# Key/value stage begun by row tile, its compression and query chunks reordered, last outputs by row tile

### What is the reference?

```python
def per_layer_embedding(h, p_i, g, w_gate, w_emb):
    gate = jax.nn.sigmoid(rmsnorm(h, g) @ w_gate)
    return h + gate * (p_i @ w_emb)

def compress_blocks(a, pe, w1, w2):
    ...
    blocks = (blocks + pe).reshape(b, g, n_cmp, CMP_LEN * d)
    return jax.nn.gelu(blocks @ w1) @ w2

def nsa_shared_kv(h, g_kv, w_kv, pe_k, w1_k, w2_k, pe_v, w1_v, w2_v):
    proj = rmsnorm(h, g_kv) @ w_kv
    parts = proj.reshape(b, t, 6, NSA_GROUPS, NSA_DK).transpose(2, 0, 3, 1, 4)
    kc, vc, ks, vs, kw, vw = parts[0], parts[1], parts[2], parts[3], parts[4], parts[5]
    k_cmp = compress_blocks(kc, pe_k, w1_k, w2_k)
    v_cmp = compress_blocks(vc, pe_v, w1_v, w2_v)
    ...

def nsa_layer(h, g_norm, w_in, w_out, k_cmp, v_cmp, k_sel, v_sel, k_win, v_win):
    proj = rmsnorm(h, g_norm) @ w_in
    q, gate, bgate = jnp.split(proj, [q_w, q_w + NSA_W], axis=-1)
    ...

# the end of the second block
        mix_out = merged @ w_out[i]
        x = layer_norm(DEEPNORM_ALPHA * x + mix_out + ple, ln_g[i], ln_b[i])
```

### What does the change do?

- Each embedding weight is one chunk of 256x1024 used by two blocks, instead of two chunks of 256x512.
- The key/value stage's transposes go by row tile: tile 0 after the first embedding half, tile 1 after the first chunk of selected values (`vs`) for tile 0. The values' four pieces are (chunk 0, tile 0), (chunk 1, tile 0), (chunk 0, tile 1), (chunk 1, tile 1), and stand before the keys; operands are written four k tiles of one row tile at a time (`rows_hi`, `rows_lo`).
- Lookahead at the second gate half there is two chunks instead of three; the lent split buffer is lent from `ks` chunk 1 on, not from `kc` chunk 0.
- Chunks of the compression move: two of the keys' run together, the values' last one stands between the two halves of `nsa_q0`. `nsa_g0` is cut around `nsa_b` and `vcmp`.
- Splitting and copying of keys takes two groups in one instruction.
- The last chunk of the output product goes by row tile; GpSimd and ScalarE finish one half of row tile 0, VectorE the other half and tile 1.

```diff
@@ half()
-        self.opened = 1 - part
+        self.opened += 1 - 2 * part
@@ slots()
-            n = SPLIT_SLOTS - 1 if lent_from <= c < lent_to else SPLIT_SLOTS
+            n = SPLIT_SLOTS - 1 if lent_from <= c + 1 <= lent_to else SPLIT_SLOTS
             i = min(range(n), key=lambda j: -1 if last_in[j] is None else last_in[j])
+            if c == lent_from:
+                i = SPLIT_SLOTS - 1
@@ build()
-    plan.slots(plan.chunk_no[("kc", 0)], plan.upto[("T", NG - 1, 1, HPG - 1)] + AHEAD)
+    plan.slots(plan.chunk_no[("ks", 1)], plan.upto[("T", NG - 1, 1, HPG - 1)] + AHEAD)
@@ weight_blocks()
-            std(f"emb{n}_{i}", src, i * HALF, 2, "nat", "P", kper=2)
+            plan.block(f"emb{n}_{i}", [((f"emb{n}", 0), src.rearrange("(k p) n -> p k n", p=P), range(2), D,
+                                        i * HALF, HALF, i == 1)], "nat", "P")
@@ tensor_order()
     r("emb1_0")
+    norm("kv", (0, 1))
     r("emb1_1")
-
-    norm("kv")
+    plan.half("vs", 0, 0, True)
+    norm("kv", (2, 3))
+    plan.half("vs", 1, 0, True)
+    plan.half("vs", 0, 1, True)
+    plan.half("vs", 1, 1, True)
     r("kc")
     r("vc")
     r("ks", [0])
     r("cmp_k", [0])
     r("ks", [1])
-    r("cmp_k", [1])
+    r("cmp_k", [1, 2])
     r("kw", [0])
-    r("cmp_k", [2, 3])
+    r("cmp_k", [3])
     r("kw", [1])
-    r("vs", [0])
+    r("vw", [0])
     m("hidT", 0)
     r("cmp_v", [0])
-    r("vs", [1])
-    r("cmp_v", [1])
+    r("vw", [1])
+    r("cmp_v", [1, 2])
     m("kcmp")
-    r("vw", [0])
-    r("cmp_v", [2, 3])
-    r("vw", [1])
-    r("nsa_q0")
+    r("nsa_q0", [0])
+    r("cmp_v", [3])
+    r("nsa_q0", [1])
     m("hidT", 1)
+    r("nsa_g0", [0])
     r("nsa_b")
     m("vcmp")
+    r("nsa_g0", [1])
     m("bgT")
-    r("nsa_g0")
...
     r("wo1", [0])
-    r("wo0", [1])
-    r("wo1", [1])
+    for part in range(MT):
+        plan.half("wo0", 1, part)
+        plan.half("wo1", 1, part)
@@ ScalarE
-                    split_until(plan.ahead(plan.upto[name]))
+                    split_until(plan.ahead(plan.upto[name], AHEAD if n else AHEAD - i))
...
+                        if n == 0 and i == 1 and m == 0:
+                            square(0, 1, 4 + MT + 1)
...
-                        for a in range(2):
-                            nc.scalar.activation(keysA[0][2 * b + a][:, at_:at_ + P], src[:, a, 0:P], ACT.Copy)
-                            ins = nc.scalar.activation(keysB[0][2 * b + a][:, at_:at_ + P], src[:, a, P:T], ACT.Copy)
+                        nc.scalar.activation(keysA7[:, 2 * b:2 * b + 2, at_:at_ + P], src[:, :, 0:P], ACT.Copy)
+                        ins = nc.scalar.activation(keysB8[:, 2 * b:2 * b + 2, at_:at_ + P], src[:, :, P:T], ACT.Copy)
...
-                squares(4, 1)
+                def rows_hi(j, g, s):
+
+                    m, k0 = divmod(KD // 2 * j, KD)
+                    misc_wait(act, "norm", "kv", j)
+                    for k in range(k0, k0 + KD // 2):
+                        ins = nc.scalar.activation(xhi[s][:, k, m * P:m * P + P],
+                                                   bank("norm", "kv", j)[:, (k - k0) * P:(k - k0) * P + P],
+                                                   ACT.Copy, scale=cv[g][:, k:k + 1])
+                    ins.then_inc(operand_hi_done, 1)
+                    xts[0] += 1
+
+                split_until(plan.chunk_no[("vs", 1)] + 1)
+                rows_hi(0, "kv", "B")
+                square(1, 1, 4 + MT + 2)
                 emb_copy(1, 0)
-                norm_hi("kv", "B")
+                rows_hi(1, "kv", "B")
+                split_until(plan.chunk_no[("kc", 0)] + 1)
+                for j in (2, 3):
+                    rows_hi(j, "kv", "B")
                 emb_copy(1, 1)
+                copy_block("vs", [vsw[0][:, m] for m in range(MT)], kv_on)
@@ VectorE
+                        if norm == "kv" and i == 1 and m == 1:
+                            norm_rows(norm, 0, asked)
...
-                norm_lo("kv", "B")
+                def rows_lo(j, g, s):
...
+                split_until(plan.chunk_no[("vs", 1)] + 1)
+                asked = norm_stats("kv", 1)
+                rows_lo(0, "kv", "B")
+                norm_rows("kv", 1, asked)
+                rows_lo(1, "kv", "B")
+                split_until(plan.chunk_no[("kc", 0)] + 1)
+                for j in (2, 3):
+                    rows_lo(j, "kv", "B")
                 blocks(0, "kc")
...
                 dve.wait_ge(stack_zero, 2)
+                split_until(plan.chunk_no[group_fill(0)[1]] + 1)
@@ the end: GpSimd, ScalarE, VectorE
-                pool.wait_ge(scaled, m + 1)
-                piece = h[:, 0, m * HALF:m * HALF + HALF]
-                nc.gpsimd.tensor_tensor(piece, piece, gain[0][:, m * HALF:m * HALF + HALF], ALU.add)\
-                    .then_inc(out_ready[0], 1)
+                    pool.wait_ge(scaled, 1)
+                    piece = h[:, 0, HALF:D]
+                    nc.gpsimd.tensor_tensor(piece, piece, gain[0][:, HALF:D], ALU.add).then_inc(first_rows_out, 1)
...
-                for b in range(2):
-                    piece = h[:, 0, b * HALF:b * HALF + HALF]
-                    nc.scalar.activation(piece, piece, ACT.Copy, scale=rstd[:, 0:1]).then_inc(scaled, 1)
+                piece = h[:, 0, HALF:D]
+                nc.scalar.activation(piece, piece, ACT.Copy, scale=rstd[:, 0:1]).then_inc(scaled, 1)
...
-                for nb in range(2):
-                    name = f"wo{nb}"
-                    split_until(plan.ahead(plan.upto[name]))
-                    for m in range(MT):
+                split_until(len(plan.chunks))
+                for m in range(MT):
+                    for nb in range(2):
+                        name = f"wo{nb}"
                         tile_wait(dve, name, m)
                         piece = h[:, m, nb * HALF:nb * HALF + HALF]
                         freed[name] = link(nc.vector.tensor_tensor(piece, piece, pair(name)[m][:], ALU.add))
                         link(nc.vector.bn_stats(stat[:, nb, m], piece))
...
+                        if m and nb == 0:
+                            dve.wait_ge(*asked)
+                            dve.wait_ge(gain_in[0], 48)
+                            scaled_rows(0, 0)
...
+                dve.wait_ge(*asked)
+                for b in range(2):
+                    scaled_rows(1, b)
```

More of the change, by code:

```diff
@@ L118, in block, with half @@
         self.blocks[name] = dict(chunks=chunks, orient=orient, xt=xt)
-    def half(self, name, i, part):
+    def half(self, name, i, part, rows=False):
         b = self.blocks[name]
@@ L130, in half @@
                 self.block_no[name] = len(self.block_no)
-            self.sched.append(("chunk", name, i, first, i == n - 1, 0))
+            self.sched.append(("chunk", name, i, first, i == n - 1, 0, rows))
         else:
@@ L134, in half @@
             self.used_up[self.chunk_no[key]] = self.uses
-            self.sched.append(("chunk", name, i, False, i == n - 1, 1))
-        self.opened = 1 - part
+            self.sched.append(("chunk", name, i, False, i == n - 1, 1, rows))
+        self.opened += 1 - 2 * part
         self.upto[name] = len(self.chunks)
@@ L431, in xt_order @@
     o += [("norm", "ple0", j) for j in range(4)] + [("p", 1)]
-    o += [("norm", "kv", j) for j in range(4)] + [("cmp", "k"), ("norm", "nsa", 0), ("norm", "nsa", 1)]
+    o += [("rows", m, half) for m in range(MT) for half in range(2)] + [("cmp", "k"), ("norm", "nsa", 0), ("norm", "nsa", 1)]
     o += [("cmp", "v"), ("norm", "nsa", 2), ("norm", "nsa", 3)]
@@ L448, in xt_needed @@
     two = 2 * half + j // 2
-    pairs = {"ret_q": "ret", "ret_k": "ret", "ret_v": "ret", "ret_g": "ret", "ple0_": "ple0", "ple1_": "ple1",
-             "nsa_q": "nsa", "nsa_g": "nsa"}
+    pairs = {"ret_q": "ret", "ret_k": "ret", "ret_v": "ret", "ret_g": "ret", "ple0_": "ple0", "ple1_": "ple1"}
     for k, n in pairs.items():
@@ L454, in xt_needed @@
     if name == "nsa_b":
-        return ("norm", "nsa", j // 2)
+        return ("norm", "nsa", 2 + j // 4)
+    if name.startswith("nsa_q") or name.startswith("nsa_g"):
+        return ("norm", "nsa", 2 + half)
     if name in ("kc", "vc", "ks", "vs", "kw", "vw"):
-        return ("norm", "kv", two)
+        return ("rows", 1, half)
     if name.startswith("ret_out"):
@@ L578, in build @@
         PT = k3("PT", 4 * 512, 4)
[L579 to L582, removed]
+        keysA7 = whi[SPLIT_SLOTS - 1][:, 0:7 * KEYS_A].rearrange("p (g n) -> p g n", n=KEYS_A)
+        keysA = [[(keysA7[:, 4 * lo + g] if 4 * lo + g < 7 else keysA_last[:]) for g in range(NG)] for lo in range(2)]
+        keysB8 = wlo[SPLIT_SLOTS - 1][:].rearrange("p (g n) -> p g n", n=2 * P)
+        keysB = [[keysB8[:, 4 * lo + g] for g in range(NG)] for lo in range(2)]
         q_hi, q_lo = xhi["B"][:, HPG:2 * HPG], xlo["B"][:, HPG:2 * HPG]
@@ L691, in build @@
         lam_done = sem("lam_done")
-        out_ready = [sem(f"out_ready{i}") for i in range(MT)]
```

(126 more changed lines are left out.)

### What did one profiled run look like?

The page is one execution under the profiler, slowest core; times in us unless marked ns, Lnnn a source line. Parts: engine busy times, 40 slices in busy tenths (PEclk is TensorE's granted clock), DMA queues, the critical chain, the costliest instruction groups (busy, mean ns, idle before and its releaser), DMA issues.

```text
span 887.1 us, 12206 instructions
## 1 busy us (share of the span) xinstructions
PE 866.7 (98%) x4854; PEld 744.2 (84%) x4854; DVE 573.4 (65%) x896; ACT 490.7 (55%) x738; POOL 37.6 (4%) x49
## 2 busy tenths in 40 slices
PE   8999999999999999899999999999999999999995
PEld 7997787788799989899898788888888887888884
DVE  5985555536778763576575556788458547667775
ACT  6434434436564755668578545755534438766630
POOL 0000000000200000000000001100020000000002
PEclk9999999999999999999999999999999999999998
DMA  8755544624467784533434445665764526455411
GB/s 311 281 199 176 190 143 143 201 95 167 173 208 240 246 267 161 188 103 94 139 97 141 137 172 171 214 214 192 268 204 156 178 95 224 157 190 190 143 48 47
DMA packets 81479, 154.34 MB, mean 174 GB/s; under 512 B 3792, under 2 KB 12112, under 8 KB 81424
## 3 DMA queue, kind: packets, MB, share of 16 engines
q1 hardware_dynamic: 79920, 149.17, 50.0%
q0 software_dynamic: 1360, 4.33, 1.7%
q10 hardware_dynamic: 144, 0.07, 0.0%
HBM read 152.51 MB, written 1.05 MB: 173 GB/s over the span
## 4 chain that ended last, share of the span: by engine, by line
PE 93%; DVE 3%; ACT 2%; issue 1%; DMA 1%; POOL 1%; POOLq 0%; SPq 0%; DVEq 0%; ACTq 0%
PE acc L2015 11%; PE acc L2016 10%; PE acc L2017 10%; PE acc L1998 9%; PE acc L2000 9%; PE acc L1999 9%; PE acc L2024 7%; PE acc L2026 7%; PE acc L2025 7%; PE misc L2176 2%; PE misc L2044 2%; DVE wlo L1353 1%; PE misc L2165 1%; PE misc L2215 1%; ACT whi L910 1%
## 5 line engine op out<-in xcount | busy, mean ns | idle before, releaser
L1353 DVE TENSOR_TENSOR wlo<-raw,whi 128x2048 fp32r<-128x2048 f32 (+2 forms) x146 | 317.0, 2189 | 96.4 <-ACT whi L910 95.6
L910 ACT ACTIVATE whi<-raw 128x2048 fp32r<-128x2048 f32 (+2 forms) x146 | 267.3, 1838 | 156.4 <-PE acc L2017 76.4
L2015 PE MATMUL acc<-whi,xhiA 128*128 128x512 f32 x272 | 109.2, 402 | 0.0
L2017 PE MATMUL acc<-whi,xloA 128*128 128x512 f32 x272 | 106.1, 390 | 0.0
L2016 PE MATMUL acc<-wlo,xhiA 128*128 128x512 f32 x272 | 106.0, 390 | 0.0
L1998 PE MATMUL acc<-whi,xhiA 128*128 128x512 f32 x240 | 93.8, 391 | 0.0
L2000 PE MATMUL acc<-whi,xloA 128*128 128x512 f32 x240 | 93.5, 389 | 0.0
L1999 PE MATMUL acc<-wlo,xhiA 128*128 128x512 f32 x240 | 93.4, 389 | 0.0
L2024 PE MATMUL acc<-xhiC,whi 128*128 128x256 f32 x256 | 73.8, 288 | 3.5 <-issue 3.5
L2026 PE MATMUL acc<-xhiC,wlo 128*128 128x256 f32 x256 | 73.2, 286 | 0.0
L2025 PE MATMUL acc<-xloC,whi 128*128 128x256 f32 x256 | 73.1, 286 | 0.0
(11 more groups left out here) (295 smaller groups left out, 1704.7 us busy)
## 6 DMA issues: line engine op xcount, KB each, us to landing
raw<-in_w_in_dram SPq DMA_DIRECT2D x36, 1024.0 KB, 5.3
raw<-in_ret_w_in_dram SPq DMA_DIRECT2D x22, 1024.0 KB, 5.2
raw<-in_nsa_w_in_dram SPq DMA_DIRECT2D x16, 1024.0 KB, 5.3
raw<-in_kv_w_dram SPq DMA_DIRECT2D x12, 1024.0 KB, 6.0
raw<-in_ret_w_out_dram SPq DMA_DIRECT2D x8, 1024.0 KB, 5.0
raw<-in_ple_w_gate_dram SPq DMA_DIRECT2D x8, 1024.0 KB, 5.7
raw<-in_nsa_w_out_dram SPq DMA_DIRECT2D x8, 1024.0 KB, 5.1
raw<-in_cmp_w_k_dram SPq DMA_DIRECT2D x4, 1024.0 KB, 5.5
```

What stands on the lines that cost most here:

```text
L910: nc.scalar.activation(whi[plan.slot[c]][:, 0:size], raw_part(c), ACT.Copy).then_inc(hi_done, 1)
L1353: nc.vector.tensor_tensor(wlo[plan.slot[c]][:, 0:size], raw_part(c), whi[plan.slot[c]][:, 0:size].bitcast(F32), ALU.subtract).then_inc(lo_ ...
L2015: nc.tensor.matmul(o, xh, hi[:, j, off:off + cols], start=start, stop=False)
L2017: ins = nc.tensor.matmul(o, xl, hi[:, j, off:off + cols], start=False, stop=stop)
```

### How fast was the old version?

| what | value |
|---|---|
| time, median of 3 (lowest, highest) | 889.7 us (888.96, 889.87) |
| the profiled execution: its time, its span | 888.96 us, 887.1 us |
| TensorE (PE) busy | 866.7 us, 98% |
| VectorE (DVE) busy | 573.4 us, 65% |
| ScalarE (ACT) busy | 490.7 us, 55% |
| GpSimd (POOL) busy | 37.6 us, 4% |
| mean DMA rate | 174 GB/s |

### What was predicted before the run?

TensorE, busy for 866.7 of 887.1 us, was taken to bound the kernel. Savings of 0.5 + 1.4 + 1.4 + 1.3 + 0.5 us summed to 5.1 us; predicted 884.6 us, range 881.5 to 887.5.

### What happened to the run time?

Run time stayed within half a per cent, up by 0.27%.

The changed kernel takes 891.52 us (median of 15 runs, 890.43 to 895.56) against 889.35 us for the kernel before (15 runs): ratio 1.0027, 95% interval [1.002, 1.0034]. It is slower by 2.2 us where 884.6 us was forecast. The two profiled executions differ by 1.5 us (spans of 888.6 and 887.1 us).

What follows compares the result with a forecast made beforehand.

Steps and rivals of the forecast that it cites:

- So only its idle time can go: Whole kernel: TensorE, busy 866.7 of 887.1 us, keeps its matmuls and transposes, so only its small idle time can go.
- one way that it named: Key/value start: first two value chunks' splits queue ahead of row operands, TensorE waits some 7 us more; slower had 0.06.
- The 3.5 us pause, "unexplained", counted at 40%: Query projections: a TensorE pause with no releaser in the trace may vanish or stay; 40% counted, 1.4 us.
- All of the 1.4 us at the key accumulators: Key column splitting: TensorE's wait for VectorE to free accumulators goes entirely through a second compression chunk and fewer, wider copies.
- About 0.5 us at the start by row tile: Start of key/value products: starting with tile 0's values saves about 0.5 of a 1.0 us wait, as narrower splits cost more.
- Half a microsecond from smaller waits: Key/value stage: some half microsecond more should come from its smaller waits.
- The tail of 1.3 us: After TensorE's last product: by row tiles, 877.5 + 3.5 + about 1.5 us ends at 882.5 instead of 883.84, gaining 1.3 us.

### Why was the prediction wrong?

The main cause: the new order put splits of weight chunks late on the engines that make them, and once a split ahead of copies that TensorE wanted back; the waits this made (9.94 us, and 2.83 us of slower products behind them) are longer than the old ones that the change removed (7.93 and 1.57 us). Most of all, the second chunk of the first query gate had its low part written only after VectorE had waited 9.51 us for the compressed values; TensorE stood for 4.33 us, and the chunk behind it took 7.28 us instead of 5.91 us. With one line that lets VectorE write that low part before its wait, the kernel took 885.39 us instead of 891.52 us, against 889.33 us for the kernel before on the same chip: this one placement is worth 6.1 us, and turns the change from slower to faster.

- **"So only its idle time can go" was the step that failed.** The forecast of 884.6 us reasoned that the matmuls stay as they are, and then summed what could be removed from the old waits. It put new waits at nothing, but for one way that it named and that did not happen; it never replayed the new list of chunks against the split buffers and the two in-order splitting engines. Of the waits in this part of the old trace, 7.93 us, nearly all did go; 9.94 us of other waits arose. And busy time is not fixed either: a chunk of 48 products takes 5.91 us at the full clock and up to 7.48 us behind a pause at a lower granted one, 1.57 us more in all before and 2.83 us after. A count of idle time leaves that out.
- **The 3.5 us pause, "unexplained", counted at 40%.** The forecast left open what made it, and so could only guess at its fate. VectorE had the low part of the second queries' first chunk queued behind the first group's scores, ended it at 366.11 us, and TensorE went on at 366.21 us. The change does contain the line that cures it; on the kernel before that line alone gave 884.12 us against 889.42 us. So this term was worth 5.3 us instead of 1.4 us. But the same change cuts the query gate around the compressed values, and made a pause of the same kind, 4.33 us, one chunk earlier: the gain was won and lost again within one stage.
- **All of the 1.4 us at the key accumulators.** That wait, before the first chunk of the window's keys, is gone, as foreseen. One key chunk earlier a wait of 2.48 us arose, because the keys' second chunk was put in the buffer of their first chunk: ScalarE could start its split only at 285.36 us, and 1.92 us of ScalarE and 2.29 us of VectorE had to fit behind 2.07 us of TensorE. Without the forced buffer the kernel took 890.02 us: the 2.48 us went, and 1.64 us came back one key chunk later. With the fourth buffer lent to the keys three are left for the chunks, and the wait moved among them.
- **About 0.5 us at the start by row tile.** The mechanism was right and the size too small: two waits of 0.30 and 1.04 us became 0.08 us. The way to the slower side that was named, splits of the first two value chunks ahead of the row operands, did not happen.
- **Half a microsecond from smaller waits.** The size came out by luck: waits of 0.56, 0.64 and 0.52 us went, and one of 1.20 us arose before the first queries, again 0.1 us after VectorE had ended a low part.
- **The embedding as one chunk was not priced at all.** Since two chunks became one, a lookahead of three reaches one chunk further. For the second layer's embedding the change shortens it; for the first layer's it doesn't, and ScalarE waited for a landing and a split ahead of the copies that free TensorE's accumulators: 1.85 us. With the lookahead there cut to two the kernel took 889.84 us.
- **The tail of 1.3 us.** The trace bears out the size: from TensorE's end to the end 8.2 us instead of 9.6 us. The working is partly luck. The forecast took 883.84 us for the end of the last two scalings, but that is the end of the first of them; the second ended at 884.50 us. It set 3.5 us from TensorE's end to the root of row tile 1; that took 4.3 us, since VectorE was still busy with a scaling of tile 0 that took 1.72 us beside a GpSimd add. And most of the gain was not named: before, the first of the two scalings ran beside a GpSimd add and took 1.69 us; after, it runs alone and takes 0.75 us, 0.9 of the 1.4 us. On the kernel before the new tail alone gave 889.04 us against 889.42 us, with an interval that includes no change, so as a saving in the median it is not shown.

With all three faults mended together (the gate's low part early, the keys' second chunk in another buffer, the shorter lookahead) the kernel took 880.62 us, 8.7 us or 1.0% under the kernel before. The change's gains were there, hidden by the new waits. The largest of them is not the reordering: the one line that writes the second queries' low parts before the scores took 5.3 us off the kernel before by itself, which leaves about 3.4 us of the 8.7 for all the rest (a difference, not a run). What stays open is the last 0.7 us: the medians differ by 2.2 us, the profiled executions by 1.5 us. Five of the changed kernel's runs have a mean granted clock of 0.991 and took 892.45 to 892.64 us, while those at 0.993 took 890.43 to 891.52 us; a further clock drop behind one of the new waits would fit. But one run at 0.994 took 892.45 us as well, and no trace shows a run at 0.991, so this is not shown.

### What carries over to other kernels?

When work is reordered on the busiest engine, walk the new order through the engines that feed it: for each chunk, when does its buffer come free, and which wait stands ahead of its split in that engine's queue? A wait named "issue" on the busy engine is read by looking at what the other engines finished within a tenth of a microsecond before it ends. And a lookahead counted in chunks changes its meaning when a chunk changes its size.

### What did the runs show of the hardware?

A short wait of TensorE can cost half as much again in clock (1.4 us behind one of 2.48 us), but not always. Behind the same 2.48 us wait for the keys' second chunk the next 48 products took 7.37 us in the changed kernel, and 6.02 us at the full clock in the kernel with the shorter embedding lookahead:

```profile
287.19:293.21 6.02, 6.02 (x50) 6.02 (x51) 4.34 (x2) 2.11 (x2) 0.00 (x0) 1.00 0.81 262
```

Behind the same 4.33 us wait they took 7.28 us in one kernel and 8.65 and 8.64 us in two others, and in the kernel with the gate's low part early a wait of 2.13 us was followed by a granted clock of 0.93 over the next 23.7 us, while one of 2.10 us at the same place, in the kernel without the forced buffer, was followed by 1.00. The Trainium skill, "TensorE: Matmul & The Clock Gate", section "Loop structure matters more than you think", says that the loop nest decides whether matmuls keep their full clock, and shows as the bad case a loop that waits for a DMA before each matmul. These traces agree that waits bring the clock down, here waits for other engines' splits, and add that the loss varies for one and the same wait.

VectorE's three-operand step on 128x512 (rows times root plus gain) takes 0.75 us by itself and 1.72 us beside a GpSimd add of two SBUF tensors. The timelines after of VectorE and GpSimd overlap there:

```profile
879.57 1.72 DVE L1985 SCALAR_TENSOR_TENSOR h<-h,rstd,gains 128x512 f32<-128x512 f32 x1
...
884.76 1.41 DVE L1985 SCALAR_TENSOR_TENSOR h<-h,rstd,gains 128x512 f32<-128x512 f32 x2 [0.52 <-POOL rstd L828]
```

```profile
879.47 1.28 POOL L903 TENSOR_TENSOR h<-h,gains 128x512 f32<-128x512 f32 x1 [0.96 <-ACT h L1361]
```

In the kernel before two of VectorE's last steps overlap such an add: the centring of 128x1024, 2.05 us there and 1.27 us after without one, and the first of the last two scalings (1.69 of their 2.35 us):

```profile
879.61 2.05 DVE L1947 SCALAR_TENSOR_TENSOR h<-h,aggr,gains 128x1024 f32<-128x1024 f32 x1
882.15 2.35 DVE L1956 SCALAR_TENSOR_TENSOR h<-h,rstd,gains 128x512 f32<-128x512 f32 x2 [0.50 <-DVE h L1947]
```

```profile
879.30 1.27 POOL L891 TENSOR_TENSOR h<-h,gains 128x512 f32<-128x512 f32 x1 [0.96 <-ACT h L1332]
...
882.03 1.26 POOL L891 TENSOR_TENSOR h<-h,gains 128x512 f32<-128x512 f32 x1
```

The Trainium skill, "GPSIMD Engine Reference", section "1. Specifications", says that GpSimd shares its SBUF interfaces with VectorE and that it contends with VectorE's instructions that have two SBUF inputs. The rows agree: the steps that slow down read two tensors from SBUF.
